# Dense layer of a decoder trunk: gate and up products with stationary weights and channels-first outputs, and both ahead of the preceding group's down products

## What was changed

Gate and up now take 128x128 pieces of the weights as the stationary operand and move the 256 tokens past them, in 24 matmuls of 256 columns a unit instead of 12 of 512. Their outputs have the channels on the partitions. `rr` is then a row: TensorE spreads it once over all partitions (two small matmuls in gate(0)), and VectorE multiplies by it twice a group. The transposes are gone; ScalarE and VectorE split the hidden values out of SBUF. The order is gate(n), up(n), down(n-1), with two halves of `o_hi`/`o_lo` in turn. The loop holds two groups instead of one and makes 4 turns instead of 10.

```diff
@@ -1036,6 +1057,9 @@
                 refine(rr, ss, xx, tt, 1.0 / D, ss_ready, n + 1)
                 for b in range(BLOCKS):
                     nc.vector.tensor_scalar(rr8[:, b], ones[:, 0:HEADS], rr[:, b:b + 1], None, ALU.mult)
+                if n == 1:
+                    for b in range(BLOCKS):
+                        nc.vector.tensor_scalar(rr_rows[:, b * P:(b + 1) * P], ones[:], rr[:, b:b + 1], None, ALU.mult)
                 nc.vector.tensor_scalar(nrr, rr, -1.0, None, ALU.mult).then_inc(rr_ready, 1)
 
             def first_input_lo(u):
...
@@ -838,39 +860,38 @@
 
                 F0, G0, A0, NG = ffn_start[layer], groups_before[layer], ffn_uses[layer], GROUPS[layer]
 
-                def gate_exp(end, i=None):
-
-                    if i is not None:
-
-                        act.wait_ge(free[1], lin(A0 + 1, 3, i))
-                    act.wait_ge(used, lin(end, GROUP_UNITS, i))
-                    by_token(eg, acc[:, 0], ACT.Exp, nrr, g_exp)
-                    by_token(silu, acc[:, 0], ACT.Copy, rr, free[0])
+                def gate_exp(n, per=0, i=None):
+
+                    act.wait_ge(free[0], lin(gate_use(n), 3 * per, i))
+                    nc.scalar.activation(eg[:], silu, ACT.Exp, scale=-1.0).then_inc(g_exp, 1)
 
                 def hidden_hi(n, per=0, i=None):
-                    act.wait_ge(hT_ps, lin(G0 + n + 1, per, i))
-                    nc.scalar.activation(o_hi[:, 0:GC].rearrange("p c n -> p (c n)"),
-                                         X[:, 0:2].rearrange("p a n -> p (a n)"), ACT.Copy).then_inc(hT_hi, 1)
-
+
+                    act.wait_ge(free[1], lin(gate_use(n), 3 * per, i))
+                    at = n % 2 * GC
+                    nc.scalar.activation(o_hi[:, at:at + GC].rearrange("p c n -> p (c n)"),
+                                         hid.rearrange("p b n -> p (b n)"), ACT.Copy).then_inc(hT_hi, 1)
+
+                def group(n, units, per=0, i=None):
+
+                    for u in range(units):
+                        split_hi(gate_start(n) + u + LEAD, GROUP_UNITS * per, i)
+                        if n == 0:
+                            at_start(2 * L + 1, u)
+                        if u == UP_UNITS - 1:
+                            gate_exp(n, per, i)
+                        if u == HIDDEN_AT - 1:
+                            hidden_hi(n, per, i)
+
+                group(0, 2 * UP_UNITS)
+                group(1, GROUP_UNITS)
+                with act.Fori(0, (NG - 1) // 2 - PEELED) as i:
+                    for n in range(2):
+                        group(n + 2, GROUP_UNITS, 2, i)
+                group(NG - 1, GROUP_UNITS)
                 for u in range(UP_UNITS):
-                    split_hi(F0 + u + LEAD)
-                    at_start(2 * L + 1, u)
-                act.wait_ge(rr_ready, 2 * L + 2)
-                gate_exp(F0 + UP_UNITS)
-                F1 = F0 + UP_UNITS
-                with act.Fori(0, NG - 1) as i:
-                    for u in range(GROUP_UNITS):
-                        split_hi(F1 + u + LEAD, GROUP_UNITS, i)
-                        if u == TURN_AT:
-                            hidden_hi(0, 1, i)
-                        if u == 2 * UP_UNITS - 1:
-                            gate_exp(F1 + u + 1, i)
-                F2 = F1 + GROUP_UNITS * (NG - 1)
-                for u in range(GROUP_UNITS - UP_UNITS):
-                    split_hi(F2 + u + LEAD)
-                    if u == UP_UNITS - 1:
-                        hidden_hi(NG - 1)
-                    at_end(2, u - (GROUP_UNITS - UP_UNITS))
+                    split_hi(gate_start(NG) + u + LEAD)
+                    at_end(2, u - UP_UNITS)
 
             split_hi(M0 + LEAD)
             input_hi(3, 3)
...
@@ -1255,68 +1279,79 @@
                     break
 
                 F0, G0, A0, NG = ffn_start[layer], groups_before[layer], ffn_uses[layer], GROUPS[layer]
-                F1 = F0 + UP_UNITS
+                silu_flat = silu.rearrange("p b n -> p (b n)")
+                silu_four = silu_flat.rearrange("p (c n) -> p c n", c=GC)
 
                 def gate_silu(step, n, per=0, i=None):
 
                     if step == 0:
+                        dve.wait_ge(used, lin(gate_start(n) + UP_UNITS, GROUP_UNITS * per, i))
+                        nc.vector.tensor_tensor(silu_four, acc[:, 0].rearrange("p b (c n) -> p (b c) n", n=BLOCKS * P),
+                                                rr_four, ALU.mult).then_inc(free[0], 1)
+                        return
+                    if step == 1:
                         dve.wait_ge(g_exp, lin(gexp[L] + 2 + n + 1, per, i))
                         nc.vector.tensor_scalar(eg[:], eg[:], 1.0, None, ALU.add).then_inc(dve_own, 1)
-                    elif step <= BLOCKS:
+                    elif step <= 1 + BLOCKS:
                         dve.wait_ge(dve_own, own.now())
-                        nc.vector.reciprocal(eg[:, step - 1], eg[:, step - 1]).then_inc(dve_own, 1)
-                    else:
-
-                        dve.wait_ge(free[0], lin(A0 + max(3 * n - 1, 1), 3 * per, i))
+                        nc.vector.reciprocal(eg[:, step - 2], eg[:, step - 2]).then_inc(dve_own, 1)
+                    elif step == 2 + BLOCKS:
+
+                        dve.wait_ge(free[0], lin(gate_use(n), 3 * per, i))
                         dve.wait_ge(dve_own, own.now())
                         nc.vector.tensor_tensor(silu, silu, eg[:], ALU.mult).then_inc(dve_own, 1)
+                    else:
+                        dve.wait_ge(dve_own, own.now())
+                        nc.vector.tensor_tensor(silu_four, silu_four, rr_four, ALU.mult).then_inc(dve_own, 1)
                     own.up()
 
                 def hidden(n, per=0, i=None):
 
-                    dve.wait_ge(used, lin(F1 + GROUP_UNITS * n + UP_UNITS, GROUP_UNITS * per, i))
+                    dve.wait_ge(used, lin(gate_start(n) + 2 * UP_UNITS, GROUP_UNITS * per, i))
                     dve.wait_ge(dve_own, own.now())
-                    for b in range(BLOCKS):
-                        ins = nc.vector.scalar_tensor_tensor(out=hid[:, b], in0=acc[:, 1, b], scalar=rr[:, b:b + 1],
-                                                             in1=silu[:, b], op0=ALU.mult, op1=ALU.mult)
-                    ins.then_inc(free[1], 1)
+                    nc.vector.tensor_tensor(hid, acc[:, 1], silu, ALU.mult).then_inc(free[1], 1)
 
                 def hidden_lo(n, per=0, i=None):
                     dve.wait_ge(hT_hi, lin(G0 + n + 1, per, i))
-                    nc.vector.tensor_tensor(o_lo[:, 0:GC].rearrange("p c n -> p (c n)"),
-                                            X[:, 0:2].rearrange("p a n -> p (a n)"),
-                                            o_hi[:, 0:GC].rearrange("p c n -> p (c n)").bitcast(F32),
+                    at = n % 2 * GC
+                    nc.vector.tensor_tensor(o_lo[:, at:at + GC].rearrange("p c n -> p (c n)"),
+                                            hid.rearrange("p b n -> p (b n)"),
+                                            o_hi[:, at:at + GC].rearrange("p c n -> p (c n)").bitcast(F32),
                                             ALU.subtract).then_inc(hT_ready, 1)
 
-                for u in range(UP_UNITS):
-                    split_lo(F0 + u + LEAD)
-                    at_start(2 * L + 1, u)
-                for step in range(SILU_STEPS):
-                    gate_silu(step, 0)
-                with dve.Fori(0, NG - 1) as i:
-                    own.enter(i, OWN_DVE_GROUP)
-                    for u in range(GROUP_UNITS):
-                        split_lo(F1 + u + LEAD, GROUP_UNITS, i)
-                        if u == UP_UNITS - 1:
-                            hidden(0, 1, i)
-                        if u == TURN_AT:
-                            hidden_lo(0, 1, i)
+                def group(n, units, per=0, i=None):
+
+                    for u in range(units):
+                        split_lo(gate_start(n) + u + LEAD, GROUP_UNITS * per, i)
+                        if n == 0:
+                            at_start(2 * L + 1, u)
+                            if u == UP_UNITS - 1:
+                                dve.wait_ge(rr_row_ps, 1)
+                                nc.vector.tensor_copy(rr_row, X[:, 0, 0:BLOCKS * P]).then_inc(dve_own, 1)
+                                dve.wait_ge(dve_own, own.up())
                         if u in silu_at:
-                            gate_silu(silu_at[u], 1, 1, i)
+                            gate_silu(silu_at[u], n, per, i)
+                        if u == HIDDEN_AT - 1:
+                            hidden(n, per, i)
+                        if u == (HIDDEN_AT if units > HIDDEN_AT else HIDDEN_AT - 1):
+                            hidden_lo(n, per, i)
                         if u >= 2 * UP_UNITS and u % DOWN_UNITS == DOWN_UNITS - 1:
                             c = (u - 2 * UP_UNITS) // DOWN_UNITS
-                            add_to_h(c, 1 - c % 2, lin(F1 + u + 1, GROUP_UNITS, i))
```

(174 more changed lines are left out.)

## The computation

```python
def rmsnorm(x, g):
    xf = x.astype(jnp.float32)
    y = xf * lax.rsqrt(jnp.mean(xf * xf, axis=-1, keepdims=True) + NORM_EPS)
    return (y * g.astype(jnp.float32)).astype(x.dtype)

def swiglu(h, wg, wu, wd):
    return (jax.nn.silu(h @ wg) * (h @ wu)) @ wd

    # in reference():
    m = rmsnorm(h, ffn_norm[layer])
    h = h + swiglu(m, dense_w_gate[i], dense_w_up[i], dense_w_down[i])
```

## Where the time went without the edit

| | kernel before |
|---|---|
| median time | 2255.45 us |
| profiled execution, span | 2253.1 us |
| PE busy | 2220.0 us (99%) |
| PE weight loads busy | 1824.2 us (81%) |
| DVE busy | 1567.1 us (70%) |
| ACT busy | 1237.9 us (55%) |
| POOL busy | 375.7 us (17%) |
| mean granted TensorE clock | 0.997 |

### One profiled run, no edit

How to read it: one execution, slowest core, us unless ns; L and a number is a source line. 1 busy time by engine, 2 the same in 40 slices (tenths; PEclk the granted TensorE clock), 3 DMA queues, 4 the chain that set the end, 5 groups by cost and what they waited for, 6 DMA issues and landing times.

```text
span 2253.1 us, 29145 instructions
## 1 busy us (share of the span) xinstructions
PE 2220.0 (99%) x10242; PEld 1824.2 (81%) x10242; DVE 1567.1 (70%) x1724; ACT 1237.9 (55%) x1524; POOL 375.7 (17%) x180
## 2 busy tenths in 40 slices
PE   9999999999999999999999999999999999999997
PEld 7888888888888888888877888888877888888875
DVE  5557686666655566665554466686679999999998
ACT  5445554454444444444435445454458788877885
POOL 2121212222222222222212111221220000000000
PEclk9999999999999999999999999999999999999999
DMA  8454554555555656555554464545589999999996
GB/s 308 164 182 149 168 201 151 191 182 188 190 182 188 203 186 204 186 186 186 186 175 161 150 200 150 187 161 196 191 314 352 369 368 367 361 381 363 363 361 233
DMA packets 258149, 517.50 MB, mean 230 GB/s; under 512 B 9444, under 2 KB 13684, under 8 KB 256628
## 3 DMA queue, kind: packets, MB, share of 16 engines
q1 hardware_dynamic: 254624, 504.61, 65.4%
q0 software_dynamic: 3312, 11.90, 1.7%
q10 hardware_dynamic: 144, 0.05, 0.0%
HBM read 510.91 MB, written 13.65 MB: 233 GB/s over the span
## 4 chain that ended last, share of the span: by engine, by line
PE 78%; DVE 10%; issue 4%; ACT 4%; DMA 3%; DVEq 0%; ACTq 0%; POOL 0%; SPq 0%; POOLq 0%
PE acc L1584 20%; PE acc L1586 20%; PE acc L1585 20%; PE acc L1874 4%; PE acc L1876 4%; PE acc L1875 4%; DVE w_lo L992 3%; DMA scr<-tokens_dram,slot_token 2%; ACT w_hi L650 2%; DMA more_raw<-in_moe_w_up 1%; PE X L1855 1%; PE X L1688 1%; DVE sm L997 1%; DVE nat L1144 1%; PE X L1612 0%
## 5 line engine op out<-in xcount | busy, mean ns | idle before, releaser
L650 ACT ACTIVATE w_hi<-raw 128x1024 fp32r<-128x1024 f32 x744 | 778.1, 1058 | 601.3 <-PE acc L1586 550.3
L992 DVE TENSOR_TENSOR w_lo<-raw,w_hi 128x1024 fp32r<-128x1024 f32 x606 | 758.0, 1269 | 473.1 <-ACT w_hi L650 470.5
L1584 PE MATMUL acc<-w_hi,a_hi 128*128 128x512 f32 x1632 | 643.3, 394 | 5.8 <-DVE w_lo L992 4.1
L1586 PE MATMUL acc<-w_hi,a_lo 128*128 128x512 f32 x1632 | 636.1, 390 | 0.0
L1585 PE MATMUL acc<-w_lo,a_hi 128*128 128x512 f32 x1632 | 635.5, 389 | 0.0
L579 POOL TENSOR_TENSOR w_lo<-raw,w_hi 128x1024 fp32r<-128x1024 f32 x138 | 338.2, 2451 | 1295.6 <-ACT w_hi L650 996.2
L1584 PEld LDWEIGHTS acc<-w_hi,a_hi 128*128 128x128 f32 x1632 | 306.5, 188 | 70.3 <-DVE w_lo L992 3.8
L1586 PEld LDWEIGHTS acc<-w_hi,a_lo 128*128 128x128 f32 x1632 | 306.3, 188 | 64.9
L1585 PEld LDWEIGHTS acc<-w_lo,a_hi 128*128 128x128 f32 x1632 | 306.7, 188 | 61.2
L1874 PE MATMUL acc<-w_hi,a_hi 128*128 128x512 f32 x752 | 301.8, 401 | 4.1 <-DVE w_lo L992 4.0
L1876 PE MATMUL acc<-w_hi,a_lo 128*128 128x512 f32 x752 | 293.6, 390 | 0.0
(11 more groups left out here) (237 smaller groups left out, 1490.9 us busy)
## 6 DMA issues: line engine op xcount, KB each, us to landing
raw<-in_w_in SPq DMA_DIRECT2D x111, 1024.0 KB, 5.1
raw<-in_moe_w_gate SPq DMA_DIRECT2D x64, 1024.0 KB, 13.2
more_raw<-in_moe_w_up SPq DMA_DIRECT2D x64, 1024.0 KB, 13.2
raw<-in_dense_w_gate SPq DMA_DIRECT2D x44, 1024.0 KB, 5.2
raw<-in_dense_w_up SPq DMA_DIRECT2D x44, 1024.0 KB, 5.1
raw<-in_dense_w_down SPq DMA_DIRECT2D x44, 1024.0 KB, 5.1
raw<-in_w_out SPq DMA_DIRECT2D x32, 1024.0 KB, 5.3
raw<-in_moe_w_down SPq DMA_DIRECT2D x32, 1024.0 KB, 12.3
```

What stands on the lines that cost most here:

```text
L650: nc.scalar.activation(w_hi[:, slot], raw_tile(tile)[1][:, u % TILE_UNITS], ACT.Copy)\
L992: nc.vector.tensor_tensor(w_lo[:, slot], raw_tile(u // TILE_UNITS)[1][:, u % TILE_UNITS], w_hi[:, slot].bitcast(F32), ALU.subtract).then_i ...
L1584: nc.tensor.matmul(dst, hi, w_hi[:, slot, c], start=first and c == 0, stop=False)
L1586: ins = nc.tensor.matmul(dst, lo, w_hi[:, slot, c], start=False, stop=last and c == UNIT_CHUNKS - 1)
```

## Expected

TensorE was taken to bound the dense mixer; +10 (matmuls) - 10 (transposes) - 4 (waits) - 3 (half clock) = -7 us, less about 2 us of that gain for new waits, gave 2250 us, range 2236 to 2274.

## Timing with the edit

Change in run time: +0.5%.

| | kernel before | kernel after |
|---|---|---|
| median time | 2255.39 us | 2266.74 us (2265.37 to 2267.38, 4 runs) |
| ratio after / before | | 1.005, interval 1.0036 to 1.0064 |
| profiled execution, span | 2253.1 us | 2263.6 us |
| dense mixer in that execution, first gate matmul to layer 1's first projection | 741.27 us | 751.60 us |

What follows compares the result with a forecast made beforehand.

Steps and rivals of the forecast that it cites:

- the price of a 256-column matmul: Gate and up in the dense mixer: 4224 matmuls of 256 columns at 0.1155 us, 488 us instead of 478, 10 us more.
- The strongest way to the other side: Gate and up: full loads not hidden behind 256 columns, 0.125 us apart, 50 us more, about 2290 us; slower by over 0.2%: 0.30.
- what is removed: Dense mixer, TensorE: transposes 10 us, waits at the last group's end 4 us, half clock after them 3 us, all saved.
- Transposes out of the sequence: Dense mixer, TensorE: eight transposes take about 0.9 us of sequence; removing them in eleven groups saves 10 us.
- The two waits at the last group's turn: End of the last group: TensorE waits of 1.50 and 2.37 us, replaced by down(9), 4 us saved.
- the 6 us at a granted clock of 0.51: After the last group's waits: slow clock costs 3 us, saved if no other wait takes their place.
- VectorE's passes make no lasting stall: Dense mixer: about two more VectorE passes over 128x1024 a group, roughly 5 us of a 66 us group, no lasting stall.
- The 2 us set aside for new waits: Allowance in the sum for small new waits, about 2 us more.

## Looking back

### Why the prediction was wrong

It said 2250 us, 2236 to 2274 in range, faster with a chance of 0.50. Measured were 2266.74 us, within the range, but slower: the ratio is 1.005 (1.0036 to 1.0064).

**The main cause.** The 2112 matmuls of 512 columns of gate and up became 4224 of 256, each with a load of 128x128 split weights of its own, and such a load is not wholly hidden behind only 256 columns. The matmuls come 0.1200 us apart, where half of the 0.2267 us of 512 columns would be 0.1133. That is 28.1 us. With gate and up put back to 512 columns, and all else of the change kept (no transposes either, so that only its time means something), the kernel took 2236.69 us, 30 us less than the kernel after. With only 64 stationary columns and the same 256 moving, it took 2238.78 us, 28 us less. Half the stationary columns also write half the PSUM partitions; that these are not the reason was not tried apart.

**The step that failed: the price of a 256-column matmul.** The prediction took 0.1155 us from two neighbours: products of 256 columns with 8 stationary ones, 0.118 us apart, and attention products with two full loads and two passes of 128 columns in 0.23 us. The first had no full load, and the second had too few columns to tell the load's own pace from the pass's. Neither had both at once. It got +10 us for what is +28.1. The attention products were in truth a warning: with the gate's matmuls cut to 128 moving columns they stayed 0.112 us apart, and with the loads also cut to 64 columns they went to 0.060. So 0.112 us is the pace of the full loads, about as long as 256 columns take to pass (0.1137), and where the two are that close the pace was about 6% above the longer one: 0.1200 here, and 0.0600 with 64 stationary and 128 moving columns, where a load's 0.056 and a pass's 0.0567 (estimates, half and a quarter of the paces above) are as close. Why they do not overlap whole at such a tie is not shown. The Trainium skill, TensorE: Matmul & The Clock Gate, section LDWEIGHTS (loading the stationary operand), gives a load as its columns divided by 1.2, in ns; worked out for 128 columns, that is an estimate of 107 ns. The 0.112 us measured agree within 5%, and the records of the loads grow by as much for each column, 0.83 ns from 8 columns (88 ns) to 128 (188 ns, and 192 among matmuls of 256 columns), with 134 ns for 64 between them. The same page of the Trainium skill, section Back-to-back issue gap, says that in a stream of loads and matmuls both set the spacing; the traces agree at 256 columns, where halving the stationary columns brought 0.1200 us down to 0.1137. That section's formula for the matmul alone gives an estimate of 0.109 us for 256 columns and 0.216 for 512; the 0.1137 and 0.2267 measured are 4 and 5% more, so the measured paces are the ones to reckon with.

**The strongest way to the other side** was named with the right mechanism, a full load that does not hide behind 256 columns, but at 0.125 us and 50 us more, a time of 2290 us; it was 0.1200 and 28.1 us more. It had been held for the less likely case, though the rows could not rule it out.

**Right: what is removed.** Transposes out of the sequence: forecast 10 us in eleven groups, measured 8.7 in ten, or 9.6 with the eleventh. The two waits at the last group's turn, 1.50 and 2.37 us, are gone, 4.2 us with their edges, and so are the 6 us at a granted clock of 0.51, that is, at 1.2 GHz after PE had stood still, which had cost 2.8 us (13 matmuls of 512 columns in 5.72 us); in the same window it is 1.00 now. Forecast were 17 us in all, measured 18.3, since a wait of 1.7 us for `h` at the mixer's end went as well, which the prediction had not listed. With gate and up at 512 columns and the transposes left out, the rest of the change made the kernel 19 us faster than before.

**Right: VectorE's passes make no lasting stall.** PE's waits show 0.3 us in front of gate and up products. The 2 us set aside for new waits did not come. Two more passes of VectorE a group had been put at 5 us of its time; its busy time in 200 us, three groups, rose from 117.75 to 123.46 us, under 2 us a group.

Put right, the sum of the steps is +28.1 - 18.3 = 9.8 us. The mixer's stretch grew by 10.3 us and the time by 11.3. What is left over, under 2 us, was not traced.

It makes no difference that consecutive matmuls accumulate into the same columns of a PSUM bank: with the two banks taken in turn the kernel took 2265.29 us, and the mixer's stretch was 751.7 us against 751.6.

### What to carry to other kernels

Price a changed matmul form by both of its sizes: find in a trace, or measure, the pace with the same stationary and the same moving columns, since one neighbour with the same moving size and another with the same stationary size miss what happens where load and pass are equally long. With full fp32r loads of 128x128, nothing of the load was seen behind 512 moving columns, and behind 256 it added 6%. Turning the product saved 9.6 us of transposes here and cost 28.1, because it halved the moving side. The waits that the new order of jobs took away are a gain of their own, 8.7 us with the half clock; whether they can be had with the old form, its transposes kept, was not tried. Starts in the timeline, not durations, show the pace.

### What the runs showed of the hardware

The pace of back-to-back fp32r matmuls at a granted clock of 1.00, in us a matmul:

| stationary columns | moving 512 | moving 256 | moving 128 |
|---|---|---|---|
| 128 | 0.2267 | 0.1200 | 0.112 |
| 64 | 0.230 | 0.1137 (between 0.113 and 0.1164) | 0.060 |

- At 128 stationary columns halving the moving ones from 256 to 128 saves only 0.008 us; at 64 it nearly halves the pace.
- Where load and pass are about equally long (128 and 256 columns, 64 and 128), the pace is 6% above a half or a quarter of the pace of 512 columns; where the pass is twice as long as the load (64 and 256) it is not.
- The records of loads last 188 or 192 ns for 128 stationary columns, 134 for 64 and 88 for 8: 0.83 ns more for each column.
- Fewer stationary columns are not always better: at 512 moving columns 64 were 0.003 us slower than 128, and the products with 8 stationary and 256 moving columns, 0.116 to 0.118 us apart, gained nothing over those with 64. Why was not tried.
- After PE had stood still for 1.50 and 2.37 us, 13 matmuls of 512 columns took 5.72 us instead of 2.95; the granted clock of that window, 1168 to 1174, is 0.51.
